# A sample half's Z products put between the prompt half's output products in an S5 and MLP layer

## The chip, the cores and the metric

One Trainium2 chip, all 8 cores, each running the same program on its own part of the batch. The metric is the device time in microseconds of the slowest core. The names used below: PE is TensorE, DVE is VectorE, ACT is ScalarE, POOL is GpSimd, SP is the engine that issues most transfers.

## The reference, cut to what matters

One layer: adaLN, then a token mixer (a bidirectional S5 state-space branch and a pooling branch, gated and merged), then a squared-ReLU MLP. The change touches the S5 branch and the order of the adaLN tiles.

```python
def token_mixer(h, s0_f, s0_b, grid_w, lp):
    z = h @ lp['w_in'] + lp['b_in']
    u_a = z[..., :D_S5]
    u_b = z[..., D_S5:D_S5 + D_POOL]
    ...
    y_f, sf = s5_direction(u_a, s0_f, ..., reverse=False)
    y_b, sb = s5_direction(u_a, s0_b, ..., reverse=True)
    v = jax.nn.gelu(y_f + y_b)
    v = v * jax.nn.sigmoid(v @ lp['w_glu'] + lp['b_glu'])
    ya = v @ lp['w_proj_a']
    yb = pool_mix(u_b, ...) @ lp['w_proj_b']
    merged = jax.nn.sigmoid(g_a) * ya + jax.nn.sigmoid(g_b) * yb
    return merged @ lp['w_out'] + lp['b_out'], sf, sb

# s5_direction: bu = B_bar u; s_t = lam_bar * s_{t-1} + bu_t; y = Re(C s) + D u
```

## The kernel before

Each core holds two halves of 1024 rows: the prompts (hf = 0, four sequences) and the sample (hf = 1, one sequence with a cached state). S5 is worked in chunks of 8 rows. "Z" products give each chunk's contribution to the state (input matrices wz times u), DVE scans the chunks, and "Y" products make the output from the states before each chunk (wy), and from the chunk itself (a block Toeplitz matrix W0R, gathered from the `kern` tensor in HBM). Everything for Z and Y goes through HBM and comes back in eight groups (gb) of eight S5 groups.
Around the change PE works in this order: the prompts' Y products with the prompts' pooling input ("ub") between them; then the sample's Z products with the prompts' pooling between them; then the glu product of the prompts, then "proj" (gates and projections), "out", layer norms, the MLP. The sample's scan runs on DVE between the glu and proj steps and later under the MLP; it starts from the cached state RS.
The four places s5wP hold the inputs of the prompts' Y products and after them those of the sample's Z products. The prompts' W0R is stored to HBM for the sample's Y products, which come much later, under the MLP. Weight tiles come through a ring that POOL's queue fills in one fixed order.

Of the kernel before, what the change touches and what calls it, by code (L numbers as in the profile page):

```python
# [9 lines left out]
ALU = mybir.AluOpType  # L10
# [16 lines left out]

J_BEGIN = (list(range(8)), [0, 1, 2, 3, 8, 9, 10, 11])
# [6 lines left out]
class Dram:  # L35


    def __init__(self, nc):
# [40 lines left out]
        self.w0 = tmp("w0", [128, 64, 128], BF16)  # L79
# [44 lines left out]
def weight_tiles(dr):  # L124
# [4 lines left out]
    t += [(("ada", w), dr.w_ada[w], 4096) for w in range(4, 6)]  # L129
    for hf in range(2):  # L130
        t += [((hf, "glu", w), dr.w_glu[w], 4096) for w in range(2)]
        for w in range(4):
            t += [((hf, "ga", w), dr.w_ga[w], 2048), ((hf, "pa", w), dr.w_pa[w], 2048),
                  ((hf, "gb", w), dr.w_gb[w], 2048), ((hf, "pb", w), dr.w_pb[w], 1024)]
            if hf == 0:
                t += [(("ada", 6 + w), dr.w_ada[6 + w], 4096)]
# [42 lines left out]
def bank_order():  # L179
# [66 lines left out]
    use("ada2", 0, 0, 2)  # L246
    banks, turn = (0, 1, 2, 3, 4, 5, 6, 7), 0
    for gb in range(8):
        use("Y", 0, 2 * gb, 2 * gb + 2)
        use("ub", 0, gb, gb + 1)  # L250
    for gb in range(8):
        use("Z", 1, 4 * gb, 4 * gb + 4)
        pooling(0, gb, gb + 1)
    pooling(0, 8, 9)
    use("gt", 0, 0, 1)
    use("fin", 0, 0, 2)
    for hf in range(2):
        use("glu", hf, 0, 16)
        for p in range(16):
            for j in (0, 2, 1, 3):  # L260
                use("proj", hf, 4 * p + j, 4 * p + j + 1)
            if hf == 0 and p % 4 == 3:
                use("ada2", 0, 2 + p // 4, 3 + p // 4)
# [28 lines left out]
def build_program():  # L292
# [48 lines left out]
    for n in ("ang", "turn", "red", "trig"):  # L341
# [26 lines left out]
           [mp.put("s5wS", [128, 4, 8, 128], BF16, at(108))]]  # L368
    RS = mp.put("RS", [128, 16, 2, 64], F32, at(108))
# [40 lines left out]
    def sems(name, n):  # L410
# [5 lines left out]
    s5w_in, u_out, uz_in = sems("s5w_in", 4), sems("u_out", 3), sems("uz_in", 3)  # L416
    wz_out = sems("wz_out", 4)
    wy_out, k_out, v_out = [sems(n, 2) for n in ("wy_out", "k_out", "v_out")]
    lam_bub_st_in, bmat_in, cmat_in, small_in, ident_in, identb_band_in, cvec_in = [
        sem(n + "_in") for n in ("lam_bub_st", "bmat", "cmat", "small", "ident", "identb_band", "cvec")]  # L420
# [5 lines left out]
    silu_made, ada_tile, mod_made, mod_step, gcol_made, w2_tile = [sem(n) for n in ("silu_made", "ada_tile_used", "mod_made", "mod_step", "gcol_made", "w2_tile_used")]  # L426
# [7 lines left out]
        sem(n) for n in ("vg_made", "mg_step", "hid_made", "hid_made_act", "xa1_made", "xa2_made", "r_made", "f_step", "affine_half", "x1_made", "y_made")]  # L434

# [62 lines left out]
    def sp():  # L498
# [15 lines left out]
        def load_uz(gb):  # L514
# [3 lines left out]
            ld(Uz[gb % 3][:], dr.u[0, gb], uz_in[gb % 3])  # L518

        def load_y(hf, gb):  # L520
# [4 lines left out]
            if hf == 1:  # L525
                ld(sw[:, 3], dr.w0[:, 8 * gb:8 * gb + 8, :], s)
# [3 lines left out]
        def load_z(gb):  # L530
            e.wait_ge(*(full_at("Y", 0, 2 * (gb + 4) + 1) if gb < 4 else full_at("Z", 1, 4 * (gb - 4) + 3)))
            ld(s5w[0][gb % 4][:, 0:2], dr.wz[gb], s5w_in[gb % 4])
            ld(s5w[0][gb % 4][:, 2], dr.u[1, gb], s5w_in[gb % 4])
# [17 lines left out]
        ld(ident[:], dr.c_ident, ident_in)  # L551
# [33 lines left out]
        for gb in range(4):  # L585
            load_y(0, gb)
        for gb in range(8):
            if gb + 4 < 8:
                load_y(0, gb + 4)
            if gb >= 4:  # L590
                load_z(gb - 4)
            store_v(0, gb)
        for gb in range(4, 8):
            load_z(gb)
        e.wait_ge(w0_in, 1024)
        ld(dr.w0, W0R[:], w0_out)
        e.wait_ge(*full_at("Y", 0, 15))
        ld(RS[:, 0], dr.st0, lam_bub_st_in)
        e.wait_ge(*free_at("gt", 0, 0))
        gate_rows = dr.gates.rearrange("k v (j p) -> (k v j) p", p=128)  # L600
        ld(gate_rows[0:32], grow[:], gates_out)
        e.wait_ge(gates_out, 16)
# [4 lines left out]
        e.wait_ge(*full_at("Z", 1, 31))  # L607
        load_gate(0, 0, gate1[0], g1_in)
        load_gate(0, 1, gb1[0], gb1_in)
# [13 lines left out]
        for hf in range(2):  # L623
            if hf == 1:
                e.wait_ge(kept_s, 32)
                e.wait_ge(w0_out, 16)
# [25 lines left out]
            if hf == 0:  # L652
                e.wait_ge(*full_at("proj", hf, 63))
# [35 lines left out]
    def pool():  # L689
# [27 lines left out]
        def load_v(gb):  # L717
            e.wait_ge(v_out[gb % 2], 128 * (gb // 2 + 1))
            e.dma_start(out=vT[0][:, gb, :], in_=dr.v[0, gb].rearrange("p j n -> p (j n)")).then_inc(v_in_q, 16)
# [1326 lines left out]
```

## Time and profile before

| | us |
|---|---|
| median of 3 timed runs | 1288.7 |
| lowest and highest | 1261.31, 1374.15 |
| the profiled execution | 1261.56 |
| span of its slowest core (core 1) | 1260.5 |
| spans of all cores | 1239.4 to 1260.5 |

| engine | busy us | share of the span |
|---|---|---|
| PE | 1030.4 | 82% |
| DVE | 763.6 | 61% |
| ACT | 505.2 | 40% |
| POOL | 293.4 | 23% |

A span is that of one core in the profiled execution. Busy time is summed over the whole span, and says nothing of a single stage; the rows further down are of the stages that the change touches. The granted clock (PEclk) is the share of TensorE's full clock that a core was given in a stretch.

### The profile page before, as it was taken

The page shows a single profiled execution, that of the slowest core. Times are in us where ns is not written, and L with a number is a line of the kernel's source. Part 1 is how long each engine was busy: PE and PEld are TensorE (multiplying, and loading weights), DVE is VectorE, ACT ScalarE, POOL GpSimd, SP SyncE. Part 2 cuts the span into 40 slices and gives each one's busy share as a digit, 9 for nine tenths or more (in the row PEclk, how much of TensorE's full clock was granted, in tenths as well). Part 3 has the DMA queues.
Part 4 walks back from the last instruction along what each step waited for, and adds up shares of the span by engine and source line. Part 5 has one row for each costly group of instructions (what it writes and reads, how often), then busy time and mean ns, then how long its engine had stood idle before and what let it go on. Part 6 is the DMA issues. An engine that isn't in the chain of part 4 may idle for free.

```text
span 1260.5 us, 20881 instructions; the slowest of 8 cores (1239.4 to 1260.5 us)
## 1 busy us (share of the span) xinstructions
PE 1030.4 (82%) x6666; PEld 525.8 (42%) x6666; DVE 763.6 (61%) x1580; ACT 505.2 (40%) x725; POOL 293.4 (23%) x308
## 2 busy tenths in 40 slices
PE   0397259096889997679998979969999799999996
PEld 0364244065434443344443445424444345444443
DVE  7897589913377889867777110557338842361167
ACT  3376478424342221278882101125215474430000
POOL 2487368701002410000006000002063200033000
PEclk9999669589899999799998978989999998999999
DMA  9895657899977688567543785499946516634524
GB/s 210 186 251 157 126 114 195 186 250 265 167 153 147 108 153 195 125 149 137 119 90 91 166 178 147 82 239 230 180 116 122 113 67 152 133 69 115 100 51 84
DMA packets 90731, 186.53 MB, mean 148 GB/s; under 512 B 48320, under 2 KB 54272, under 8 KB 82176
## 3 DMA queue, kind: packets, MB, share of 16 engines
q0 software_dynamic: 15936, 78.42, 37.0%
q1 hardware_dynamic: 58400, 92.94, 26.7%
q10 hardware_dynamic: 16288, 13.83, 3.4%
q8 instruction: 56, 0.92, 0.3%
q14 instruction: 51, 0.42, 0.1%
HBM read 219.29 MB, written 40.08 MB: 206 GB/s over the span
## 4 chain that ended last, share of the span: by engine, by line
PE 46%; DVE 22%; DMA 12%; issue 9%; ACT 4%; POOL 4%; DVEq 1%; SPq 1%; ACTq 0%; POOLq 0%
PE psum L859 22%; PE psum L1156 10%; PE psum L1145 5%; DVE T1S L1779 4%; DMA RS<-st 3%; DVE T1S L1776 3%; POOL W0R L749 2%; DMA vT<-v 2%; DVE RS L1783 2%; PE psum L853 2%; DVE T2S L1777 2%; DMA Cm<-cmat 2%; DMA s5wS<-u 2%; PE psum L953 2%; PE psum L944 2%
## 5 line engine op out<-in xcount | busy, mean ns | idle before, releaser
L859 PE MATMUL psum<-h2T,wring 128*128 128x512 bf16 x1024 | 224.2, 382 | 6.0 <-ACT h2T L1194 6.0
L1156 PE MATMUL psum<-wring,hid 128*128 128x512 bf16 x768 | 174.4, 390 | 7.0 <-ACT hid L1419 4.7
L859 PEld LDWEIGHTS psum<-h2T,wring 128*128 128x128 bf16 x1024 | 100.5, 98 | 128.9 <-issue 10.4
L1918 DVE TENSOR_TENSOR rl<-psum,gate 128x512 f32<-128x512 f32 x32 | 22.1, 691 | 159.7 <-PE psum L1156 147.0
L1156 PEld LDWEIGHTS psum<-wring,hid 128*128 128x128 bf16 x768 | 76.1, 100 | 102.4 <-issue 17.4
L1432 ACT ACTIVATE rl<-psum,bias 128x512 f32<-128x512 f32 x128 | 87.2, 683 | 68.7 <-PE psum L859 63.2
L714 POOL DMA_DIRECT2D wring<-w x32 | 17.1, 535 | 360.6 <-PE psum L859 235.6
L859 PE MATMUL psum<-hTP,wring 128*128 128x512 bf16 x384 | 88.3, 384 | 1.7 <-ACT ZS L1176 1.4
L1900 DVE TENSOR_TENSOR hid<-rl 128x512 bf16<-128x512 f32 x48 | 41.8, 882 | 58.9 <-ACT rl L1432 58.9
L1072 PE MATMUL psum<-vT,wring 128*128 128x512 bf16 x256 | 57.0, 386 | 12.4 <-DMA vT<-v 12.4
L1779 DVE TENSOR_TENSOR T1S<-T1S,T2S 128x128 f32<-128x128 f32 x128 | 58.2, 454 | 13.4
L1478 ACT ACTIVATE sig<-psum,bias 128x512 f32<-128x512 f32 x32 | 22.0, 688 | 99.3 <-PE psum L859 87.7
L1182 ACT ACTIVATE lnsA<-lnsA,epsT 128x1 f32<-128x1 f32 x32 | 8.5, 290 | 128.5 <-DVE lnsA L1926 118.7
L859 PE MATMUL psum<-vgT,wring 128*128 128x512 bf16 x224 | 54.1, 385 | 6.2 <-DVE vgT L1813 6.2
L1145 PE MATMUL psum<-wring,hid 128*128 128x512 bf16 x256 | 57.1, 387 | 2.2 <-DMA wring<-w 2.2
L859 PEld LDWEIGHTS psum<-hTP,wring 128*128 128x128 bf16 x384 | 37.3, 99 | 47.3 <-issue 5.2
L787 POOL TENSOR_TENSOR xj<-xj,gb 128x1024 f32<-128x1024 f32 x16 | 37.7, 2355 | 80.6 <-DMA xj<-xin 51.3
L1866 DVE TENSOR_TENSOR tmpf<-psum,sig 128x512 f32<-128x512 f32 x32 | 22.1, 692 | 48.8 <-PE psum L859 44.0
L841 PE MATMUL psum<-cTb,wring 128*128 128x2 bf16 x384 | 11.3, 164 | 48.7 <-DMA wring<-w_ada 44.7
L1419 ACT ACTIVATE hid<-rl 128x512 bf16<-128x512 f32 x80 | 50.0, 624 | 2.5 <-ACT rl L1432 0.4
L1783 DVE TENSOR_TENSOR RS<-T1S,ZS 128x128 f32<-128x128 f32 x128 | 41.3, 323 | 15.3 <-DVE T1S L1779 5.2
L853 PE MATMUL psum<-ident,xsl 128*128 128x128 f32 x128 | 25.1, 380 | 28.7 <-ACT xsl L1187 20.3
(231 smaller groups left out, 1968.1 us busy)
## 6 DMA issues: line engine op xcount, KB each, us to landing
wring<-w POOLq DMA_DIRECT2D x32, 1024.0 KB, 11.3
wring<-w_ada POOLq DMA_DIRECT2D x12, 1024.0 KB, 16.6
xsl<-xin SPq DMA_DIRECT2D x16, 512.0 KB, 10.5
xj<-xin SPq DMA_DIRECT2D x128, 64.0 KB, 2.4
x1s<-xj SPq DMA_DIRECT2D x16, 512.0 KB, 5.2
xf<-x1s SPq DMA_DIRECT2D x16, 512.0 KB, 10.6
yout<-xf SPq DMA_DIRECT2D x124, 64.0 KB, 15.7
wy<-WYb ACTq DMA_DIRECT2D x16, 256.0 KB, 3.7
```

Of the source, the lines that this page charges most:

```text
L787: e.tensor_tensor(out=xs[hf][tb][:], in0=xs[hf][tb][:], in1=gb[hf][:], op=ALU.add).then_inc(done, 1)
L853: t = e.transpose(b[:, q * 128:(q + 1) * 128], xs[4 * grp + q][:, ct * 128:(ct + 1) * 128], ident[:])
L859: t = e.matmul(b[:], lhsT=wv[:, k, cols], rhs=rhs[:, k, ts], start=(k == 0), stop=(k == nk - 1))
L1072: t = e.matmul(b[:], lhsT=wv[:, k, 128 * mm:128 * mm + 128], rhs=chunked(vT[hf][:, k, :], th), start=(k == 0), stop=(k == 7))
L1145: t = e.matmul(b[:], lhsT=hid[:, 8 * ks + k, tb * 128:(tb + 1) * 128], rhs=wv[:, k, :], start=(ks == 0 and k == 0), stop=(ks == 3 and k == 7))
L1156: t = e.matmul(b[:], lhsT=hid[:, 8 * ks + k, tb * 128:(tb + 1) * 128], rhs=wv[:, k, :], start=(ks == 0 and k == 0), stop=(ks == 3 and k == 7))
L1419: e.activation(out=hid[:, m, th * 512:(th + 1) * 512], in_=rl[hf][it % 4][:], func=AF.Square).then_inc(hid_made_a, 1)
L1432: evicted(e.activation(out=rl[hf][it % 4][:], in_=b[:], func=AF.Relu, bias=b1T[:, m:m + 1], scale=1.0), "w1", hf, it)
L1776: e.tensor_tensor(out=T1S[:], in0=cur, in1=AA[:], op=ALU.mult).then_inc(scan_s, 1)
L1779: e.tensor_tensor(out=T1S[:], in0=T1S[:], in1=T2S[:], op=ALU.add).then_inc(scan_s, 1)
L1783: e.tensor_tensor(out=nxt, in0=T1S[:], in1=zslot(c, 1), op=ALU.add).then_inc(scan_s, 1)
L1900: e.tensor_tensor(out=hid[:, m, th * 512:(th + 1) * 512], in0=r[:], in1=r[:], op=ALU.mult).then_inc(hid_made, 1)
```

## The change

- The sample's Z products of group gb - 1 now follow the Y and ub products of group gb, so all of them lie in the stage of the prompts' Y products; only pooling is left between that stage and glu. The evictions of ACT and DVE follow this order.
- The inputs of the first five groups of Z have five places of their own (s5z) and are loaded before the Y loop; the last three use places of s5wP that Y has left.
- PE uses six PSUM banks in the first half of the Y stage, eight after.
- Of the adaLN weight tiles, 4 and 5 came ahead of the glu tiles; they now come among the proj tiles, and their products, and the first transpose of the gates, in the proj stage (table ADA_P).
- W0R is no longer stored from SBUF ahead of the load of the cached state. 16 transfers from `kern` in HBM to w0 in HBM take its place, issued behind the loads of xj and of the gates. The cached state RS is loaded as soon as Z group 4 is done.
- POOL's load of v group gb into vT also waits for a Z group, as vT lies over the new places.
- The bias step of POOL and a few semaphores follow.

The diff, with small hunks left out:

```diff
--- before.py
+++ after.py
@@ -25,6 +25,8 @@
            ("proj", 11): (7,), ("proj", 13): (8,), ("proj", 15): (9,), ("J", 0): (10,),
            **{("w1", max(3 * b - 27, b - 3)): (b,) for b in range(11, 31)}, ("w1", 64): (31,)}
 
+ADA_AT = ((4, 5), (6,), (7,), (8, 9))
+ADA_P = {1: (0,), 3: (1,), 7: (2,), 11: (3,), 15: (4, 5)}
 J_BEGIN = (list(range(8)), [0, 1, 2, 3, 8, 9, 10, 11])
 J_LAG = (0, 1)
 J_MOD = (7, 10)
@@ -76,7 +78,7 @@
         self.wz = tmp("wz", [8, 128, 2, 8, 128], BF16)
         self.wy = tmp("wy", [8, 128, 2, 8, 128], BF16)
         self.kern = tmp("kern", [8, 128, 2, 240], BF16)
-        self.w0 = tmp("w0", [128, 64, 128], BF16)
+        self.w0 = tmp("w0", [128, 2, 8, 4, 128], BF16)
         self.u = tmp("u", [2, 8, 128, 8, 128], BF16)
         self.v = tmp("v", [2, 8, 128, 8, 128], BF16)
         self.hs = tmp("hs", [128, 8, 1024], BF16)
@@ -126,14 +128,13 @@
     t = [(("ada", w), dr.w_ada[w], 4096) for w in range(4)]
     t += [(("ua", w), dr.w_ua[w], 4096) for w in range(2)]
     t += [((0, "ub"), dr.w_ub[0], 4096)]
-    t += [(("ada", w), dr.w_ada[w], 4096) for w in range(4, 6)]
     for hf in range(2):
         t += [((hf, "glu", w), dr.w_glu[w], 4096) for w in range(2)]
         for w in range(4):
             t += [((hf, "ga", w), dr.w_ga[w], 2048), ((hf, "pa", w), dr.w_pa[w], 2048),
                   ((hf, "gb", w), dr.w_gb[w], 2048), ((hf, "pb", w), dr.w_pb[w], 1024)]
             if hf == 0:
-                t += [(("ada", 6 + w), dr.w_ada[6 + w], 4096)]
+                t += [(("ada", a), dr.w_ada[a], 4096) for a in ADA_AT[w]]
         t += [((hf, "out", w), dr.w_out[w], 4096) for w in range(2)]
         if hf == 0:
             t += [((1, "ub"), dr.w_ub[0], 4096)]
@@ -243,24 +244,29 @@
     ua(1, 3, 6)
     pair("w0", 7)
     ua(1, 6, 8)
-    use("ada2", 0, 0, 2)
-    banks, turn = (0, 1, 2, 3, 4, 5, 6, 7), 0
+    banks, turn = (0, 1, 2, 3, 4, 5), 0
     for gb in range(8):
+        if gb == 4:
+            banks, turn = (0, 1, 2, 3, 4, 5, 6, 7), 0
         use("Y", 0, 2 * gb, 2 * gb + 2)
         use("ub", 0, gb, gb + 1)
+        if gb:
+            use("Z", 1, 4 * gb - 4, 4 * gb)
+    use("Z", 1, 28, 32)
     for gb in range(8):
-        use("Z", 1, 4 * gb, 4 * gb + 4)
         pooling(0, gb, gb + 1)
     pooling(0, 8, 9)
-    use("gt", 0, 0, 1)
     use("fin", 0, 0, 2)
     for hf in range(2):
         use("glu", hf, 0, 16)
         for p in range(16):
             for j in (0, 2, 1, 3):
                 use("proj", hf, 4 * p + j, 4 * p + j + 1)
-            if hf == 0 and p % 4 == 3:
-                use("ada2", 0, 2 + p // 4, 3 + p // 4)
+            if hf == 0:
+                for k in ADA_P.get(p, ()):
+                    use("ada2", 0, k, k + 1)
+                if p == 4:
+                    use("gt", 0, 0, 1)
             if hf == 1 and 8 <= p < 12:
                 use("out", 1, 2 * (p - 8), 2 * (p - 8) + 2)
         use("out", hf, 8 * hf, 16)
@@ -366,6 +372,7 @@
     W0R = mp.put("W0R", [128, 64, 128], BF16, at(32))
     s5w = [[mp.put("s5wP%d" % i, [128, 3, 8, 128], BF16, at(66 + 6 * i)) for i in range(4)],
            [mp.put("s5wS", [128, 4, 8, 128], BF16, at(108))]]
+    s5z = [mp.put("s5z%d" % i, [128, 3, 8, 128], BF16, at(90 + 6 * i)) for i in range(5)] + s5w[0][0:3]
     RS = mp.put("RS", [128, 16, 2, 64], F32, at(108))
     nsT = mp.put("nsT", [64, 8, 128], F32, at(48))
 
@@ -413,17 +420,17 @@
     full, free = sems("bank_full", 8), sems("bank_free", 8)
     w_in = sems("weights_in", NWSEM)
     x_in, x1_out, y_out = sems("x_in", 8), sems("x1_out", 8), sem("y_out")
-    s5w_in, u_out, uz_in = sems("s5w_in", 4), sems("u_out", 3), sems("uz_in", 3)
+    s5w_in, u_out, z_in = sems("s5w_in", 4), sems("u_out", 3), sems("z_in", 5)
     wz_out = sems("wz_out", 4)
     wy_out, k_out, v_out = [sems(n, 2) for n in ("wy_out", "k_out", "v_out")]
-    lam_bub_st_in, bmat_in, cmat_in, small_in, ident_in, identb_band_in, cvec_in = [
-        sem(n + "_in") for n in ("lam_bub_st", "bmat", "cmat", "small", "ident", "identb_band", "cvec")]
+    lam_bub_st_in, bmat_in, cmat_in, small_in, identb_band_in, cvec_in = [
+        sem(n + "_in") for n in ("lam_bub_st", "bmat", "cmat", "small", "identb_band", "cvec")]
     w0_in, w0_out, v_in, v_in_q, hs_out, hs_in, pbs_out, pbs_in, ns_out, gates_out, g1_in, gb1_in, g2_in, ln1_in, ln2_in = [
         sem(n) for n in ("w0_in", "w0_out", "v_in", "v_in_swdge", "hs_out", "hs_in", "pbs_out", "pbs_in", "ns_out", "gates_out", "gate1_in", "gate1_bias_in", "gate2_in", "ln1_in", "ln2_in")]
     su_step, wz_made, angle_made, trig_made, pw_made, pg_made, pz_made, bb_made, md_made = [
         sem(n) for n in ("setup_step", "wz_made", "angle_made", "trig_made", "powers_made", "pg_made", "pz_made", "bb_made", "md_made")]
     g_step, g_made, g_used, wy_made, ln_pool = [sem(n) for n in ("g_step", "g_made", "g_used", "wy_made", "ln_done_pool")]
-    silu_made, ada_tile, mod_made, mod_step, gcol_made, w2_tile = [sem(n) for n in ("silu_made", "ada_tile_used", "mod_made", "mod_step", "gcol_made", "w2_tile_used")]
+    silu_made, ada_tile, mod_made, gcol_made, w2_tile = [sem(n) for n in ("silu_made", "ada_tile_used", "mod_made", "gcol_made", "w2_tile_used")]
     eps_set = sem("eps_set")
     bn_half, bn_done, sd_done, rs_done = [{k: sem(n + k) for k in KINDS} for n in ("bn_half_", "bn_done_", "sd_done_", "rs_done_")]
     nb_done, ln_done = [{k: sem(n + k) for k in ("A", "J2")} for n in ("nb_done_", "ln_done_")]
@@ -432,6 +439,10 @@
     y_forward = sem("y_forward")
     vg_made, mg_step, hid_made, hid_made_a, xa1_made, xa2_made, r_made, f_step, aff_half, x1_made, y_made = [
         sem(n) for n in ("vg_made", "mg_step", "hid_made", "hid_made_act", "xa1_made", "xa2_made", "r_made", "f_step", "affine_half", "x1_made", "y_made")]
+
+    def z_inputs(gb):
+
+        return (z_in[gb], (48, 48, 32, 0, 0)[gb] + 32) if gb < 5 else (s5w_in[gb - 5], 96)
 
     tiles = weight_tiles(dr)
     places = ring_places(tiles)
@@ -515,7 +526,7 @@
             if gb >= 3:
                 e.wait_ge(*full_at("Z", 0, 4 * (gb - 3) + 3))
             e.wait_ge(u_out[gb % 3], 128 * (gb // 3 + 1))
-            ld(Uz[gb % 3][:], dr.u[0, gb], uz_in[gb % 3])
+            ld(Uz[gb % 3][:], dr.u[0, gb], z_in[gb % 3])
 
         def load_y(hf, gb):
             before = gb - (4 if hf == 0 else 1)
@@ -523,14 +534,15 @@
                 e.wait_ge(*full_at("Y", hf, 2 * before + 1))
             sw, s = (s5w[0][gb % 4], s5w_in[gb % 4]) if hf == 0 else (s5w[1][0], s5w_in[0])
             if hf == 1:
-                ld(sw[:, 3], dr.w0[:, 8 * gb:8 * gb + 8, :], s)
+                ld(sw[:, 3].rearrange("p (s g) c -> p s g c", s=2), dr.w0[:, :, gb], s)
             ld(sw[:, 0:2], dr.wy[gb], s)
             ld(sw[:, 2], dr.u[hf, gb], s)
 
         def load_z(gb):
-            e.wait_ge(*(full_at("Y", 0, 2 * (gb + 4) + 1) if gb < 4 else full_at("Z", 1, 4 * (gb - 4) + 3)))
-            ld(s5w[0][gb % 4][:, 0:2], dr.wz[gb], s5w_in[gb % 4])
-            ld(s5w[0][gb % 4][:, 2], dr.u[1, gb], s5w_in[gb % 4])
+            if gb >= 5:
+                e.wait_ge(*full_at("Y", 0, 2 * (gb - 1) + 1))
+            ld(s5z[gb][:, 0:2], dr.wz[gb], z_inputs(gb)[0])
+            ld(s5z[gb][:, 2], dr.u[1, gb], z_inputs(gb)[0])
 
         def store_v(hf, gb):
             for g4 in range(2):
...
@@ -584,29 +596,23 @@
         e.wait_ge(g_step, 64)
         for gb in range(4):
             load_y(0, gb)
+        e.wait_ge(*full_at("w0", 0, 15))
+        e.wait_ge(*full_at("A", 1, 15))
+        for gb in range(5):
+            load_z(gb)
         for gb in range(8):
             if gb + 4 < 8:
                 load_y(0, gb + 4)
-            if gb >= 4:
-                load_z(gb - 4)
+            if 5 <= gb + 1 < 8:
+                load_z(gb + 1)
             store_v(0, gb)
-        for gb in range(4, 8):
-            load_z(gb)
-        e.wait_ge(w0_in, 1024)
-        ld(dr.w0, W0R[:], w0_out)
-        e.wait_ge(*full_at("Y", 0, 15))
+        e.wait_ge(*full_at("Z", 1, 19))
         ld(RS[:, 0], dr.st0, lam_bub_st_in)
-        e.wait_ge(*free_at("gt", 0, 0))
         gate_rows = dr.gates.rearrange("k v (j p) -> (k v j) p", p=128)
-        ld(gate_rows[0:32], grow[:], gates_out)
-        e.wait_ge(gates_out, 16)
 
         def load_gate(hf, kind, dst, s):
             ld(dst[:], dr.gates[kind, hf, :].partition_broadcast(128), s)
 
-        e.wait_ge(*full_at("Z", 1, 31))
-        load_gate(0, 0, gate1[0], g1_in)
-        load_gate(0, 1, gb1[0], gb1_in)
         e.wait_ge(*free_at("fin", 0, 1))
         for ri in range(2):
             for q in range(4):
@@ -623,7 +629,7 @@
         for hf in range(2):
             if hf == 1:
                 e.wait_ge(kept_s, 32)
-                e.wait_ge(w0_out, 16)
+                e.wait_ge(w0_out, 256)
                 for gb in range(8):
                     load_y(1, gb)
                     if gb:
@@ -650,6 +656,17 @@
                 for j in range(8):
                     ld(xj[hf][tb][16 * j:16 * j + 16, :], tile_rows(dr.xin, hf, tb, j), x_in[tb])
             if hf == 0:
+                e.wait_ge(*free_at("gt", 0, 0))
+                ld(gate_rows[0:32], grow[:], gates_out)
+                e.wait_ge(gates_out, 16)
+                load_gate(0, 1, gb1[0], gb1_in)
+                load_gate(0, 0, gate1[0], g1_in)
+                for i in range(2):
+                    e.wait_ge(k_out[i], 64)
+                for i in range(8):
+                    for s in range(2):
+                        ld(dr.w0[16 * i:16 * i + 16, s].rearrange("h b g c -> (b g) h c"),
+                           dr.kern.rearrange("b (g h) s c -> s (b g) h c", h=32)[s, :, 0:16, (7 - i) * 16:(7 - i) * 16 + 128], w0_out)
                 e.wait_ge(*full_at("proj", hf, 63))
                 ld(ln1[0][:], dr.ln1.partition_broadcast(128), ln1_in)
                 ld(hTr[0][:], dr.hs, hs_in)
@@ -716,6 +733,7 @@
 
         def load_v(gb):
             e.wait_ge(v_out[gb % 2], 128 * (gb // 2 + 1))
+            e.wait_ge(*full_at("Z", 1, 4 * (0, 0, 1, 1, 1, 2, 2, 2)[gb] + 3))
             e.dma_start(out=vT[0][:, gb, :], in_=dr.v[0, gb].rearrange("p j n -> p (j n)")).then_inc(v_in_q, 16)
 
         def g_block(sub):
@@ -771,14 +789,14 @@
                 e.dma_start(out=bandS[:].rearrange("p a b -> p (a b)"), in_=dr.c_bands).then_inc(identb_band_in, 16)
                 e.dma_start(out=wpool[:].rearrange("p a b -> p (a b)"), in_=dr.w_pool[0]).then_inc(identb_band_in, 16)
             if sub == 11:
-                load_to(9)
+                load_to(tile_no[0, "glu", 1] + 1)
         e.wait_ge(*free_at("A", 1, 15))
         for blk in range(8):
             gather(blk)
-        load_to(tile_no[0, "glu", 1] + 1)
+        load_to(tile_no[0, "pb", 0] + 1)
         for gb in range(8):
             load_v(gb)
-        load_to(tile_no["ada", 6] + 1)
+        load_to(tile_no["ada", 5] + 1)
 
         def add_bias(hf, xs, gb, second, g_sem, g_count, done, lo, hi):
             e.wait_ge(g_sem, g_count)
@@ -787,9 +805,9 @@
                 e.tensor_tensor(out=xs[hf][tb][:], in0=xs[hf][tb][:], in1=gb[hf][:], op=ALU.add).then_inc(done, 1)
 
         row = 0
-        for i in range(tile_no["ada", 6] + 1, tile_no[0, "w2", 7] + 1):
+        for i in range(tile_no["ada", 5] + 1, tile_no[0, "w2", 7] + 1):
             load_to(i + 1)
-            for key, steps in (((0, "pb", 2), (4, 5)), ((0, "pb", 3), (8, 9, 10, 11)), ((0, "out", 1), (13, 14))):
+            for key, steps in (((0, "pb", 3), (9, 10)), (("ada", 8), (11, 12)), ((0, "out", 0), (13, 14)), ((0, "out", 1), (15, 16))):
                 if i == tile_no[key]:
                     for step in steps:
                         e.wait_ge(mg_step, step)
@@ -907,13 +925,13 @@
 
         def z(hf, gb):
             if hf == 0:
-                e.wait_ge(uz_in[gb % 3], 16 * (gb // 3 + 1))
+                e.wait_ge(z_in[gb % 3], 16 * (gb // 3 + 1))
                 e.wait_ge(*free_at("wz", 0, 2 * gb))
                 e.wait_ge(*free_at("wz", 0, 2 * gb + 1))
                 w, u = WZT[gb % 4], Uz[gb % 3]
             else:
-                e.wait_ge(s5w_in[gb % 4], 64 + 32 * (gb // 4 + 1))
-                w, u = s5w[0][gb % 4], s5w[0][gb % 4][:, 2]
+                e.wait_ge(*z_inputs(gb))
+                w, u = s5z[gb], s5z[gb][:, 2]
             for g4 in range(2):
                 for ri in range(2):
                     j = 4 * gb + 2 * g4 + ri
@@ -933,7 +951,7 @@
                 if hf == 0 and gb % 4 == 0:
                     e.wait_ge(kept_p[gb // 4], 8)
                 sw = s5w[hf][gb % 4 if hf == 0 else 0]
-                e.wait_ge(*((s5w_in[gb % 4], 32 * (gb // 4 + 1)) if hf == 0 else (s5w_in[0], 128 + 48 * (gb + 1))))
+                e.wait_ge(*((s5w_in[gb % 4], 32 * (gb // 4 + 1)) if hf == 0 else (s5w_in[0], 96 + 48 * (gb + 1))))
                 banks, parts = [], []
                 for g4 in range(2):
                     b = fill("Y", hf, 2 * gb + g4)
...
@@ -1043,16 +1061,15 @@
         w0(7)
         for ct in range(6, 8):
             ua(1, ct)
-        ada2(0)
-        ada2(1)
         for gb in range(8):
             y(0, gb, gb + 1)
             ub(0, hT[0], gb, gb + 1)
+            if gb:
+                z(1, gb - 1)
+        z(1, 7)
         for gb in range(8):
-            z(1, gb)
             pooling(0, gb, gb + 1)
         pooling(0, 8, 9)
-        gates(0)
         for ri in range(2):
             b = fill("fin", 0, ri)
             for q in range(4):
@@ -1102,8 +1119,11 @@
                     e.wait_ge(vg_made, 16 * hf + 16)
                 dense("proj", hf, 4 * p + 1, wpa, ms, vgT[hf], ts)
                 dense("proj", hf, 4 * p + 3, wpb, ms, (pbT[0], pbT2)[hf], ts, 4)
-                if hf == 0 and p % 4 == 3:
-                    ada2(2 + p // 4)
+                if hf == 0:
+                    for k in ADA_P.get(p, ()):
+                        ada2(k)
+                    if p == 4:
+                        gates(0)
                 if hf == 1 and 8 <= p < 12:
                     out(p - 8)
             for tb in range(4 * hf, 8):
...
@@ -1398,14 +1418,16 @@
             keep_p(1, blk - 1)
         keep_p(1, 7)
         e.wait_ge(kept_p[1], 8)
-        y(0)
         for gb in range(8):
-            for j in range(4 * gb, 4 * gb + 4, 2):
-                z_out(1, j)
+            y(0, gb, gb + 1)
+            for j in range(4 * gb - 4, 4 * gb, 2):
+                if gb:
+                    z_out(1, j)
+        for j in (28, 30):
+            z_out(1, j)
+        for gb in range(8):
             pooling(0, gb, gb + 1)
         pooling(0, 8, 9)
-        e.wait_ge(*full_at("gt", 0, 0))
-        evicted(copy(grow[:], bank("gt", 0, 0)[0:32, 0:128]), "gt", 0, 0)
         e.wait_ge(*full_at("fin", 0, 1))
         for ri in range(2):
             b = got("fin", 0, ri)
@@ -1481,6 +1503,9 @@
                     e.wait_ge(*free_at("proj", hf, 4 * p - 1))
                 evicted(e.activation(out=sig[hf][1][:], in_=b[:], func=AF.Sigmoid, bias=binT[:, 20 + m:21 + m], scale=1.0), "proj", hf, 4 * p + 2)
                 keep(("proj", p))
+                if hf == 0 and p == 5:
+                    e.wait_ge(*full_at("gt", 0, 0))
+                    evicted(copy(grow[:], bank("gt", 0, 0)[0:32, 0:128]), "gt", 0, 0)
                 if hf == 1 and 9 <= p < 14:
                     j_step(p - 9)
             for s in range(5 * hf, begin[7] + lag + 4):
...
@@ -1743,22 +1768,23 @@
         scales("A", 1, 6)
         scales("A", 1, 7)
         scan_p_rounds(7, 32 + P_LAG)
-        ada2(0)
-        ada2(1)
 
         def gates(i):
             m, bo = ((2, boutT), (5, b2T))[i]
             for k in ((0, 1), (6, 7))[i]:
                 e.wait_ge(*free_at("ada2", 0, k))
             src = modT[:, 8 * m:8 * m + 8, :].rearrange("p j v -> p v j")
-            e.tensor_scalar(out=gcol[:, 2 * i], in0=src, scalar1=1.0 / ALPHA, scalar2=None, op0=ALU.mult).then_inc(mod_step, 1)
-            e.wait_ge(mod_step, i + 1)
+            ch.done(e.tensor_scalar(out=gcol[:, 2 * i], in0=src, scalar1=1.0 / ALPHA, scalar2=None, op0=ALU.mult))
+            ch.ready()
             e.tensor_tensor(out=gcol[:, 2 * i + 1], in0=gcol[:, 2 * i], in1=bo.unsqueeze(1).broadcast_to([128, 2, 8]), op=ALU.mult).then_inc(gcol_made, 1)
 
-        gates(0)
         e.wait_ge(hs_out, 16)
-        ub(0, 0, 8)
-        for j in range(1, 32, 2):
+        for gb in range(8):
+            ub(0, gb, gb + 1)
+            for j in range(4 * gb - 3, 4 * gb, 2):
+                if gb:
+                    z_out(1, j)
+        for j in (29, 31):
             z_out(1, j)
 
         def pooling(hf):
@@ -1804,7 +1830,7 @@
                 if it == at_:
                     last_affine(0, tb)
 
-        e.wait_ge(w0_out, 16)
+        e.wait_ge(*full_at("Y", 0, 15))
         for hf in range(2):
             for it in range(16):
                 m, th = divmod(it, 2)
@@ -1872,8 +1898,10 @@
                 e.tensor_tensor(out=mgT[hf][:, m, th * 512:(th + 1) * 512], in0=tm[0][:], in1=tm[1][:], op=ALU.add).then_inc(mg_step, 1)
                 if hf == 0:
                     scan_steps(12 + 2 * p, 14 + 2 * p)
-                    if p % 4 == 3:
-                        ada2(2 + p // 4)
+                    for k in ADA_P.get(p, ()):
+                        ada2(k)
+                    if p == 3:
+                        gates(0)
                 elif 8 <= p < 13:
                     if p == 8:
                         e.wait_ge(g1_in, 32)
```

## Rows read from the trace of the kernel before

**Rows 1.** Windows, core 1: stretch, length, busy us (x instructions) by engine, PEclk, DMA share, GB/s.
```profile
251.00:293.00 42.00, 41.09 (x386) 26.12 (x388) 5.54 (x12) 12.41 (x18) 3.23 (x6) 0.88 1.01 257
293.00:331.00 38.00, 22.40 (x355) 16.50 (x355) 11.09 (x17) 20.63 (x37) 3.75 (x7) 0.82 1.02 250
...
363.00:461.00 98.00, 97.67 (x528) 45.38 (x529) 78.31 (x170) 29.82 (x40) 25.91 (x22) 0.98 0.73 133
```

**Rows 2.** Waits of PE from 220 to 365 us: total, times, longest.
```profile
PE psum L923 <- DMA s5wP<-u: 12.4, 4, 5.3
PE psum L859 <- DVE vgT L1813: 4.7, 1, 4.7
```

**Rows 3.** Chain that ended last, in order of time (215 to 380 us): start, us, what.
```profile
242.01 9.35 DMA W0R<-kern
...
303.59 32.25 DMA RS<-st
...
363.33 16.74 PE psum L859 x69
```

More of the change, by code:

```diff
@@ L550, in sp @@
         ld(bias[:], dr.bias, small_in)
-        ld(ident[:], dr.c_ident, ident_in)
+        ld(ident[:], dr.c_ident, small_in)
         ld(mask[:], dr.c_mask, small_in)
@@ L1000, in pe @@
         filled(t, "ada1", 0, 0)
-        e.wait_ge(ident_in, 16)
+        e.wait_ge(small_in, 64)
         e.wait_ge(identb_band_in, 16)
@@ L1320, in act @@
         modulated("A", 0, 1, hT[0], sc1p, sh1)
-        e.wait_ge(small_in, 48)
+        e.wait_ge(small_in, 64)
         ua(0, 0)
@@ L1680, in dve @@
         wz_products(0)
-        e.wait_ge(small_in, 48)
+        e.wait_ge(small_in, 64)
         tt(dsum[:], dcol[:, 0], dcol[:, 1], ALU.add)
```

## The prediction

> The change acts between the first Y product of the prompts and the start of proj, on a stretch of the path that sets the end. PE is full while Y and ub run, then for 38 us does the sample's Z products and the pooling at 22.4 us of work [rows 1]; 12.4 us of that stage are waits for Z's inputs, which can't come before Y leaves its places [rows 2]. Both stages move 250 GB/s or more with the DMA engines full. Behind them the cached state takes 32.25 us to land, since it queues behind the 2 MB store of W0R, and DVE starts glu's gating late, so that proj waits another 4.7 us [rows 2, 3].
>
> After: Z's work, about 10 us of the 22.4, is added to the 42 us of Y; five of eight groups are there beforehand. Pooling alone takes some 10 us, bound by evictions. So 80 us become 62, less 18. The state's load no longer trails the store: glu runs at PE's pace, and the 4.7 us go too. Against it: 3.8 MB of Z inputs, at 250 GB/s 15 us of transfer, are asked for while the last gather of W0R is landing (9.35 us already), which may start Y 4 us later [rows 3]. PE's two ada tiles move from idle time into proj, which is full at 97.67 of 98 us, and DVE is nearly full there as well: 2 us [rows 1]. Waits for v, whose stores and loads still share full DMA engines, give back another 3 us. Sum: -18 - 4.7 + 4 + 2 + 3, about -14 us on 1261.6. Nothing after proj changes its length; DVE bounds the layer norms as before.
>
> The strongest way to a slower kernel: the DMA engines bound the Y stage, Z's prefetch holds up the gather and the loads of Y, and the 16 transfers from HBM to HBM in small pieces starve proj's weights, 10 us and more, ending at 1274.
>
> I predict 1248 us, with a range from 1234 to 1274. The chance of faster by over 2% is 0.18, of within 2% 0.76, of slower by over 2% 0.06.

## The result, and the profile after

The change made the kernel slightly slower. After it the median of five runs is 1268.22 us, before it 1261.31 us over five runs (the first three stand in the table above), and the ratio is 1.006 with a 95% interval of 1.0036 to 1.0085: some 7.5 us more, where 14 us less were forecast. A few single runs lie much higher, with the cores of a die at a lower granted clock; the ratio leaves those out.

The profiled execution took 1266.93 us. Its slowest core is core 0, with a span of 1265.8 us; before, it was core 1 with 1260.5 us. The cores of one execution differ by 16 us or more, so below a stage is followed by the median of the eight cores in each profiled execution. The table gives the start of the first or last instruction of a kind, in us from the start of the core.

| median of 8 cores | before | after | difference |
|---|---|---|---|
| first Y product of the prompts | 251.2 | 250.8 | -0.4 |
| last Z product of the sample | 323.0 | 311.4 | -11.6 |
| first glu product | 326.4 | 321.8 | -4.6 |
| first merge step of proj (DVE, mgT) | 367.8 | 356.6 | -11.2 |
| first out product | 460.6 | 455.5 | -5.1 |
| last merge step of proj | 461.0 | 458.4 | -2.6 |
| first product with gate 1 (DVE, tmpr), start of the layer norm stage | 464.8 | 464.1 | -0.7 |
| last product with gate 1, its end | 519.6 | 525.2 | +5.6 |
| first w1 product | 544.5 | 548.9 | +4.4 |
| first Y product of the sample | 701.1 | 705.3 | +4.2 |
| span | 1255.9 | 1260.5 | +4.6 |

So the change is 11 us ahead when proj's results begin to be merged, has lost that at the end of proj, and is 5.6 us behind at the end of the layer norm stage, and that is what the span keeps. The two halves of the story are in different places: less was won ahead of glu than the work allowed, and what was won was spent in proj and out.

The windows of core 0 after the change, cut at its own stages: Y with Z, pooling, glu, proj, out (stretch, length, busy us with instruction counts by engine in the order PE, PE's weight loads, DVE, ACT, POOL, then granted clock, DMA share, GB/s).

```profile
252.00:315.00 63.00, 54.02 (x656) 36.37 (x656) 15.12 (x24) 20.55 (x35) 3.78 (x7) 0.81 0.85 232
315.00:324.00 9.00, 6.94 (x65) 4.61 (x66) 0.07 (x1) 8.62 (x16) 1.07 (x2) 1.00 0.71 153
324.00:352.00 28.00, 28.00 (x132) 12.66 (x131) 21.08 (x63) 14.67 (x21) 0.54 (x1) 1.00 0.53 111
352.00:459.00 107.00, 102.99 (x634) 48.96 (x633) 74.84 (x171) 30.59 (x42) 24.70 (x25) 0.98 0.93 156
459.00:502.00 43.00, 30.91 (x141) 13.25 (x137) 33.42 (x57) 4.80 (x9) 6.24 (x7) 0.84 0.70 163
```

Beside [rows 1] two things stand out. Y and Z together keep PE busy 54.02 of 63 us, so 9 us are idle. And the out stage takes 43 us for 30.91 us of work; before, core 1 took 31.6 (its first out product at 461.8, the next product after out at 493.4).

Both idle stretches of PE were followed by some 5 us at a granted clock of 0.50, the 1.2 GHz level, after it had been 1.00 in the work ahead of them. Here are the two stretches on core 0, the wait first and then what followed it; 5 us at half the clock are an estimated 2.5 us on top of each wait.

```profile
272.00:281.00 9.00, 0.78 (x22) 0.65 (x16) 0.99 (x2) 1.09 (x2) 0.55 (x1) 0.69 0.97 312
281.00:286.00 5.00, 5.00 (x45) 3.85 (x41) 0.69 (x1) 1.68 (x3) 0.54 (x1) 0.50 0.78 196
459.00:471.00 12.00, 2.06 (x21) 0.85 (x17) 8.78 (x17) 0.00 (x0) 4.75 (x4) 0.68 0.98 206
471.00:476.00 5.00, 4.81 (x12) 1.81 (x13) 0.95 (x2) 0.00 (x0) 0.00 (x0) 0.50 0.99 244
```

What PE waited for on core 0 (total, times, longest), the lines that are new against [rows 2]. The wait for Z's inputs is gone, and so is the one for DVE's gating ahead of proj, on every core; three others have come:

```profile
PE psum L1105 <- DMA wring<-w_out: 10.1, 1, 10.1
...
PE psum L941 <- ACT YgP L1293: 8.2, 1, 8.2
...
PE psum L877 <- DMA wring<-w_pb: 3.9, 1, 3.9
```

Every core shows all three: 8.1 to 10.1 us for w_out, 6.7 to 9.4 us for ACT's YgP, 2.0 to 3.9 us for w_pb.

**The wait of 8.2 us in the Y stage.** SP's queue on core 0 in order of time (start, length of the issue, what):

```profile
245.19 5.30 SPq L513 DMA_DIRECT2D s5z<-u  x1
250.54 0.45 SPq L513 DMA_DIRECT2D s5z<-wz  x1
251.03 10.74 SPq L513 DMA_DIRECT2D s5z<-u  x1
261.88 1.85 SPq L513 DMA_DIRECT2D s5wP<-wy  x1
263.77 0.84 SPq L513 DMA_DIRECT2D s5wP<-u  x1
264.76 5.06 SPq L513 DMA_DIRECT2D v<-YgP  x4
```

ACT in the same stretch:

```profile
267.27 1.09 ACT L1196 ACTIVATE ZS<-psum 128x512 bf16<-128x512 f32 x2 [2.42 <-PE psum L942]
279.87 1.09 ACT L1293 ACTIVATE YgP<-psum 128x512 bf16<-128x512 f32 x2 [11.51 <-DMA v<-YgP]
```

The last of the ten issues for five groups of Z inputs held SP for 10.74 us, and only then could SP ask for the first four stores of v, at 264.76; on core 1 before the change it did at 257.8. The chain of waits shows these stores landing 11.04 us after 268.69. ACT has two tiles of Yg, and must know that the first one's store has landed before it writes the third: it stood for 11.51 us, and PE behind it for want of a PSUM bank (a bank of TensorE's output memory, which ACT empties). The Z inputs themselves landed 20.0 to 28.7 us after they were asked for.

**The wait of 10.1 us in the out stage.** PE on core 0 at the end of proj:

```profile
457.57 1.74 PE L859 MATMUL psum<-cTb,wring 128*128 128x2 bf16 x64
459.17 1.89 PE L1105 MATMUL psum<-wring,mgT 128*128 128x512 bf16 x8
471.19 28.85 PE L1105 MATMUL psum<-wring,mgT 128*128 128x512 bf16 x120 [10.14 <-DMA wring<-w_out]
```

POOL's queue there, first before the change (core 1), then after it (core 0):

```profile
436.68 0.54 POOL L714 DMA_DIRECT2D wring<-w_out  x1
437.38 0.53 POOL L714 DMA_DIRECT2D wring<-w_out  x1 [0.17 <-issue]
```

```profile
438.92 0.54 POOL L731 DMA_DIRECT2D wring<-w_out  x1
...
457.41 0.57 POOL L731 DMA_DIRECT2D wring<-w_out  x1 [5.65 <-PE psum L877]
```

The second w_out tile is asked for 20 us later, at the end of proj, and the wait named is PE's: its last product with a tile of the ring. The ring holds 40 KB a partition. Counted through the order of tiles, the second w_out tile lay over `pb 2` and adaLN tile 8 before, which proj has done with by then (`ga`, `pa`, `gb` and `pb` with a number are proj's weight tiles of that quarter). With adaLN tiles 8 and 9 both in the last quarter it lies over `ga 3` and `pa 3`, which are in use until proj's last step. In the same way `gb 1` lands on `ga 0` in the second quarter, and PE waits 3.9 us for `pb 1` behind it.

**Why DVE waits longer in proj.** What DVE waited for most in proj, before (core 1) and after (core 0), in the stretch from 355 to 465 us:

```profile
DVE tmpf L1866 <- PE psum L859: 8.5, 5, 3.9
```

```profile
DVE tmpf L1892 <- PE psum L877: 20.6, 9, 7.0
```

From the first merge step to the last, DVE took 93.2 us before and 101.8 us after, and in between it waited for PE 4.5 us before and 15.6 us after (medians of cores). In the first half of proj PE sets the pace: each of the sixteen steps has 28 products of 216 ns, 6.05 us, where DVE's part takes 4.6 us when nothing delays it, and after the change DVE waited 0.9 to 1.9 us in seven of them on core 0. So a gap in PE's work there is not made up: PE stands for 3.9 us until 381.4, and DVE's next merge step waits 7.0 us.

In the second half DVE has no such waits. POOL's eight bias steps on xj run there, and while one runs, a DVE instruction takes some 2 us longer, which makes a step of DVE 6.6 us, more than PE's 6.05: the scan's `T1S<-T1S,T2S`, 0.29 us otherwise, took 2.82 us beside this one (core 0, after):

```profile
457.71 2.82 DVE L1805 TENSOR_TENSOR T1S<-T1S,T2S 128x128 f32<-128x128 f32 x1
```

```profile
458.00 2.36 POOL L805 TENSOR_TENSOR xj<-xj,gb 128x1024 f32<-128x1024 f32 x1
```

Before, all eight end ahead of proj's last merge step and lengthen DVE's instructions by 16.9 us in all. The change moved them later ("the bias step of POOL"): one now comes behind the last merge step, and 13.8 us lie ahead of it and 2.0 us behind (medians of cores).

**The DMA engines in proj.** The 16 transfers from `kern` to w0 are asked for from 400.63 us on. From 420 to 440 us the engines' share was 0.62 before (core 1) and is 1.01 after (core 0):

```profile
420.00:440.00 20.00, 20.00 (x122) 9.50 (x121) 17.70 (x33) 6.63 (x9) 8.62 (x6) 1.00 0.62 101
```

```profile
420.00:440.00 20.00, 19.92 (x122) 9.49 (x120) 17.90 (x34) 5.12 (x7) 8.68 (x6) 1.00 1.01 154
```

### The profile page after: what moved, and what is told of

Same layout as the page of the kernel before. It is cut to its first block, busy times and chain, and to the rows that moved or that the text cites. A ratio compares the mean times of both kernels' runs of the same rounds, so it can differ in the third digit from the quotient of the medians.

```text
span 1265.8 us, 20909 instructions; the slowest of 8 cores (1249.3 to 1265.8 us)
## 1 busy us (share of the span) xinstructions
PE 1031.3 (81%) x6666; PEld 522.5 (41%) x6666; DVE 766.2 (61%) x1580; ACT 505.0 (40%) x725; POOL 294.4 (23%) x308
## 4 chain that ended last, share of the span: by engine, by line
PE 50%; DVE 20%; DMA 12%; issue 7%; ACT 5%; SPq 5%; DVEq 1%; ACTq 1%; POOL 0%; POOLq 0%
PE psum L877 25%; PE psum L1176 7%; SPq L513 5%; PE psum L1165 4%; PE psum L1105 3%; PE psum L1089 3%; DMA s5wS<-u 3%; DVE RS L1809 2%; DVE T1S L1805 2%; DMA vT<-v 2%; DVE T1S L1802 2%; PE psum L871 2%; DVE T2S L1803 2%; PE psum L971 1%; PE psum L962 1%
## 5 line engine op out<-in xcount | busy, mean ns | idle before, releaser
L1805 DVE TENSOR_TENSOR T1S<-T1S,T2S 128x128 f32<-128x128 f32 x128 | 55.7, 435 | 13.4
L1165 PE MATMUL psum<-wring,hid 128*128 128x512 bf16 x256 | 55.4, 379 | 1.9 <-DMA wring<-w 1.9
L1809 DVE TENSOR_TENSOR RS<-T1S,ZS 128x128 f32<-128x128 f32 x128 | 41.4, 323 | 15.4 <-DVE T1S L1805 5.2
## 6 DMA issues: line engine op xcount, KB each, us to landing
wring<-w_ada POOLq DMA_DIRECT2D x12, 1024.0 KB, 13.2
```

Source lines behind the costliest of these rows:

```text
L1165: t = e.matmul(b[:], lhsT=hid[:, 8 * ks + k, tb * 128:(tb + 1) * 128], rhs=wv[:, k, :], start=(ks == 0 and k == 0), stop=(ks == 3 and k == 7))
L1805: e.tensor_tensor(out=T1S[:], in0=T1S[:], in1=T2S[:], op=ALU.add).then_inc(scan_s, 1)
L1809: e.tensor_tensor(out=nxt, in0=T1S[:], in1=zslot(c, 1), op=ALU.add).then_inc(scan_s, 1)
```

## The experiments

All are the changed kernel with an edit. Ratios are to the kernel before, timed beside it on the same chip; the last two kernels of the table were timed on another chip than the four above them. A difference of two ratios carries both intervals, some 4 us either way, so the stages' medians of the profiled executions stand beside them.

| kernel | ratio, 95% | first glu | first, last merge of proj | last gate-1 product |
|---|---|---|---|---|
| before | 1 | 326.4 | 367.8, 461.0 | 519.6 |
| changed | 1.0060 (1.0036 to 1.0085) | 321.8 | 356.6, 458.4 | 525.2 |
| tiles back, gate tiles ahead of v | 1.0117 (1.007 to 1.0163) | 334.2 | 370.6, 464.6 | 526.4 |
| second w_out tile in its own place | 1.0029 (1.0009 to 1.0049) | 322.5 | 357.4, 458.6 | 520.2 |
| Z loads spread | 1.0002 (0.9983 to 1.0022) | 311.6 | 346.4, 448.9 | 514.5 |
| own place and spread | 0.9982 (0.996 to 1.0004) | 313.2 | 348.0, 450.1 | 511.2 |
| tiles back, v first | 0.9998 (0.9978 to 1.0017) | 325.6 | 360.4, 455.4 | 517.7 |
| tiles back, v first, spread | 0.9925 (0.9897 to 0.9953) | 317.4 | 352.2, 447.6 | 509.9 |

### The adaLN tiles back where they were, the gate tiles asked for ahead of v

```diff
-ADA_AT = ((4, 5), (6,), (7,), (8, 9))
-ADA_P = {1: (0,), 3: (1,), 7: (2,), 11: (3,), 15: (4, 5)}
+ADA_AT = ((6,), (7,), (8,), (9,))
+ADA_P = {3: (2,), 7: (3,), 11: (4,), 15: (5,)}
...
     t += [((0, "ub"), dr.w_ub[0], 4096)]
+    t += [(("ada", w), dr.w_ada[w], 4096) for w in range(4, 6)]
...
+        ada2(0)
+        ada2(1)
         for gb in range(8):
             y(0, gb, gb + 1)
```

POOL's bias steps follow the tiles in this edit too: two stand behind proj's last merge step.

> The changed kernel with the adaLN tiles 4 and 5 and their products back ahead of the glu tiles, and one adaLN tile after each quarter of proj, as before the change; the interleaved Z products, the five places and the late W0R and gate transfers stay. Theory A (the moved tiles push proj's and out's weights onto ring places that are freed late, so that the second w_out tile is asked for only when proj ends): PE's 10.1 us wait for w_out in the out stage is gone, the out stage takes 28 us again in place of 40, and the kernel comes out 9 to 12 us below the changed one, near 1257 us, a ratio of 0.995 to 0.998 to the kernel before. Rival B (the late weights come from full DMA engines, by the 16 transfers from HBM to HBM): the wait for w_out stays at 5 us or more and the time stays within 3 us of the changed kernel's 1268.

Measured: 1.0117, slower than the changed kernel. The wait for w_out is gone on all eight cores, and that for w_pb is at most 1.2 us, as A said, but POOL's queue shows why the rest fails: with the tiles in their old order the first gate tile's place is that of the ub tile, and this edit still asked for it ahead of v.

```profile
316.30 0.53 POOL L733 DMA_DIRECT2D wring<-w_ga  x1 [72.25 <-PE psum L982]
```

All loads of v came after 318 us and glu began at 334.2. The edit brought a wait of its own, so the time says nothing of what A or B costs; of use are only the waits, and that proj's merges took 94.0 us once more.

### The second w_out tile in a place of its own

```diff
+    out1_own = mp.put("own_out0", [128, 16384], BF16, at(88))
...
+                if key == (0, "out", 0):
+                    e.dma_start(out=out1_own[:].rearrange("p (a b) -> p a b", b=2048)[:, ::7], in_=tiles[i + 1][1].rearrange("p (a b) -> p a b", b=2048)).then_inc(w_in[(i + 1) % NWSEM], 16)
```

> The changed kernel with one thing more: the second w_out tile of the prompts goes to 8 KB a partition of its own, asked for right behind the first w_out tile, and not to its ring place; all other tiles keep their places, order and waits. Theory A: the 10.1 us wait is gone, out begins its second product at once, the kernel is 8 to 11 us below the changed one, 1257 to 1260 us, ratio 0.996 to 0.999. Rival B (DMA engines full): the tile lands late all the same and at least 5 us of the wait stay. Rival C (DVE sets the end of this stretch, so PE's wait costs nothing): the wait goes, the time stays at 1268, ratio 1.006.

Measured: 1.0029, about 4 us below the changed kernel by the ratios. On core 0 the tile is asked for at 438.15 and PE waits 3.0 us in place of 10.1:

```profile
PE psum L1112 <- DMA own_out<-w_out: 3.0, 1, 3.0
```

The last gate-1 product comes 5.0 us earlier, though out and proj begin no sooner, so C falls. By the ratios the late place costs about 4 us, half of what A said, and their intervals leave that open by 4 us either way.

B is right in part. A tile in its own place, asked for 21 us before PE was ready for it, is still late on every core, by 3.0 to 5.0 us: it took 24.2 us to land on core 0, where the second w_out tile took 21.4 us on core 1 before the change. The place explains most of the 8 to 10 us; the rest goes with the full DMA engines (a share of 1.01 from 420 to 440 us in this kernel too).

### The loads of Z's inputs spread

```diff
-        for gb in range(5):
-            load_z(gb)
+        load_z(0)
         for gb in range(8):
             if gb + 4 < 8:
                 load_y(0, gb + 4)
-            if 5 <= gb + 1 < 8:
+            if gb + 1 < 8:
                 load_z(gb + 1)
```

> The changed kernel with the loads of Z's inputs spread: one group is asked for before the Y loop, each next one at the head of the loop's next turn, in the same places, where the changed kernel asks for five groups (3.8 MB) at once. Theory D (the five prefetched groups stand in the same queue ahead of the first stores of v, which ScalarE needs to have landed before it may write its third output tile): the 11.5 us wait of ScalarE and PE's 8.2 us behind it are gone or under 3 us, glu starts about 8 us earlier than the changed kernel's 322 us (median of cores), and the kernel is 6 to 9 us below the changed one, near 1261. Rival E (the stage is bound by the bytes that its transfers move): the wait only moves to Z's or Y's inputs and glu starts at 320 us or later.

Measured: 1.0002, 7.3 us below the changed kernel by the ratios. SP asks for the first stores of v at 260.04 on core 0, and the ten issues no longer pile up:

```profile
259.23 0.66 SPq L513 DMA_DIRECT2D s5z<-u  x1
260.04 2.70 SPq L513 DMA_DIRECT2D v<-YgP  x4
```

ACT still waits for v on this core, 6.8 us in all, but in two pieces, and PE behind it 1.5 us in place of 8.2 (0 to 1.5 us on all cores):

```profile
ACT YgP L1292 <- DMA v<-YgP: 6.8, 2, 5.6
```

```profile
PE psum L940 <- ACT YgP L1292: 1.5, 1, 1.5
```

glu begins at 311.6, 10.2 us earlier. The first Y product to glu now takes 62 us (249.6 to 311.6), where it was 71.0. The same bytes are moved in both kernels, so it was what stood ahead of the stores in the queue, as D said, and not their sum, as E did. How much of it is SP being held in an issue (the stores are asked for 4.7 us sooner) and how much their slower landing, no run separates.

### Both edits together

> Both edits together: the second w_out tile in a place of its own, and Z's loads spread. If theories A and D hold and the two costs are in series on the path, their gains add up: 16 to 20 us below the changed kernel, 1248 to 1252 us, ratio 0.989 to 0.993, which is near the predicted time. If one hides behind the other (DVE or the DMA engines set the pace between them), the sum is clearly less than the two single gains, and the time stays at 1256 or above.

Measured: 0.9982, that is 9.8 us below the changed kernel, where the two single gains of 3.9 and 7.3 us add to 11.2. They are additive within the intervals, but the time stays well above the 1248 to 1252 us that was expected: glu begins 13.2 us ahead of the kernel before, and the last gate-1 product only 8.4 us ahead. Proj's merges take 102.1 us in this kernel too. PE still waits for `pb 1` (2.1 to 4.3 us) and for the second w_out tile (2.4 to 5.1 us). The place of w_out is thus not the whole cost of the moved tiles.

### The adaLN tiles back, with v asked for first

The first edit again, with one line changed, so that POOL asks for v before it waits for the gate tiles' places:

```diff
-        load_to(tile_no[0, "pb", 0] + 1)
+        load_to(tile_no[0, "glu", 1] + 1)
         for gb in range(8):
             load_v(gb)
```

> The changed kernel with the adaLN tiles 4 and 5 and their products back ahead of the glu tiles, as in the first such run, but with POOL's queue asking for v before it waits for the places of the first gate tiles (that run had the wait of 72 us ahead of the loads of v, and glu started 12 us late for it). Theory A, now with the whole of the moved tiles' cost (median of cores: proj's DVE steps took 101.8 us with the change and 93.2 before, and the layer norm stage behind it 61.1 and 54.8): proj takes 94 us again, the layer norm stage 55, glu still starts near 322 us, and the kernel is 10 to 14 us below the changed one, 1254 to 1258 us, ratio 0.995 to 0.998. Rival F (proj is longer because it starts earlier, while the transfers of xj, the gates and W0R still run): proj stays at 99 us or more with the tiles back, and the kernel gains at most the 4 us that the place for w_out alone gave.

Measured: 0.9998, 7.8 us below the changed kernel by the ratios, less than the 10 to 14 us expected, as glu begins 3.8 us later than in it and not at 322 us. The edit also moves the places and times at which POOL asks for the gate tiles, and POOL's bias steps. Proj's merges take 95.0 us, not 101.8, and the layer norm stage 55.4, not 61.1. Here is PE on core 3, the slowest of this run: out starts at once, and neither of its tiles is waited for.

```profile
457.61 0.94 PE L861 MATMUL psum<-cTb,wring 128*128 128x2 bf16 x32
458.41 24.33 PE L1109 MATMUL psum<-wring,mgT 128*128 128x512 bf16 x112
```

Rival F falls: xj, the gates and W0R go their new way in this kernel too, with the DMA engines at a share of 1.00 to 1.05 from 420 to 440 us, and proj is short again. DVE's waits for PE between the first and last merge step fall from 15.6 to 9.0 us (before: 4.5). The moved bias steps do not explain it: beside them DVE's instructions are 12.3 us longer ahead of the last merge step and 3.1 us behind it, 15.4 in all, where the changed kernel has 15.8.

### The same with Z's loads spread

> The same kernel with Z's loads spread as well (one group ahead of the Y loop, each next one at the head of the loop's next turn). If the moved adaLN tiles and the batch of Z loads are the two costs, each in series on the path, glu starts near 312 us, proj takes 94 us, and the kernel is some 20 us below the changed one: 1245 to 1250 us, ratio 0.988 to 0.992. If another bound takes over (rival: DVE's sample scan or the transfers set proj's pace once it starts earlier), it is no better than the kernel with both the place for w_out and the spread loads, 1258 us.

Measured: 0.9925 (0.9897 to 0.9953), by the ratios 17 us below the changed kernel and 9.5 us below the kernel before. glu begins at 317.4, not at 312, and the time of 1254.49 us lies above the 1245 to 1250 that were expected. The rival of another bound falls, as the kernel is clearly below 0.9982. The two costs add up, 7.8 us for the tiles and 9.2 us for the loads.

glu begins 5.8 us later than with the tiles left in proj and the loads spread. PE waits for Z's inputs (`s5z<-u`) 0.5 to 6.5 us on the eight cores, where it was 0 to 1.8 us; which transfer holds them up, no run shows.

Behind proj the trace shows where the rest goes. The last merge step is 13.4 us ahead of the kernel before, the first gate-1 product 10.4 us. Between the two lie two of POOL's bias steps, and DVE's instructions beside them are 3.1 us longer on the median core (here core 1: the merge step takes 0.69 us otherwise, the scan step 0.29):

```profile
450.31 1.87 DVE L1903 TENSOR_TENSOR mgT<-tmpf,tmpf 128x512 bf16<-128x512 f32 x1
...
452.68 2.25 DVE L1810 TENSOR_TENSOR T1S<-T1S,T2S 128x128 f32<-128x128 f32 x1
```

```profile
449.25 2.36 POOL L806 TENSOR_TENSOR xj<-xj,gb 128x1024 f32<-128x1024 f32 x1
452.44 2.35 POOL L806 TENSOR_TENSOR xj<-xj,gb 128x1024 f32<-128x1024 f32 x1 [0.82 <-DVE mgT L1903]
```

## Why the prediction was wrong

It said 14 us less, 1248 us; measured were 1268.22 us, 7 us more. The main cause is what was counted as 2 us of work: two adaLN weight tiles moved into proj, where they pushed later weight tiles onto ring places that are freed late. With these tiles and their products put back (POOL's requests for tiles and its bias steps follow them), and the rest of the change kept, the ratio to the kernel before fell from 1.0060 to 0.9998, or 7.8 us, and that although glu began 3.8 us later. The second cause, of nearly the same size, is that five groups of Z inputs were asked for at once: with the same loads spread over the loop, and nothing else touched, the ratio was 1.0002, 7.3 us less than the changed kernel. Each of the two gains is uncertain by some 4 us. Either cost alone eats what the rest of the change brings; with both taken away the kernel took 0.9925 of the time before.

- **"Both stages become 62 us, less 18": wrong in size.** The Z products did fit between the Y products, and their last one came 11.6 us earlier. But from the first Y product to glu it still took 71.0 us, not 62 (median of cores). The 62 us themselves were right: with the loads of Z spread the stretch took just that. A first part of the error is in the reading: the 80 us ran to 331 us, but glu began at 327.4 on that core, and the median of cores had 75.2 us from the first Y product to glu, so 13 us were to be had against 62, and not 18. A second part, 7 to 9 us, is one wait that the change made itself: ten transfers for Z stood in SP's queue ahead of the stores of v, one issue held SP for 10.74 us, ACT waited 11.51 us for the first stores to land before it could reuse a tile, and PE 8.2 us behind it, after which it ran 5 us at a granted clock of 0.50. The forecast had seen the 3.8 MB as a delay to W0R's gather (4 us), and asked nothing about the stores behind them in the same queue. The gather was not late: the first Y product came at 250.8 us, where it had come at 251.2. The 3 us for waits for v did not come as such either: on no core did PE wait for v ahead of glu.
- **The order of the queue.** The trace's order is plain: stores asked for at 264.76 us, behind that queue, had landed at 279.7. The Trainium skill, page "DMA: Bandwidth & Descriptors", section "Queues, rings and completion order", says that on each DMA engine the descriptors of one queue are consumed in the order of its ring. The trace agrees with that, and the spread loads, 7.3 us faster with the same bytes, do as well; what SP's long issue adds to it is not separated.
- **"The load of the cached state no longer trails the store, 4.7 us go": right.** DVE's first scan step, and with it the gating of glu, came at 326.4 us where it had come at 338.1, proj's first merge step 11.2 us earlier, though glu began only 4.6 us earlier. PE's wait for the gating ahead of proj, 4.7 us on the slowest core before, is gone on every core.
- **"PE's two adaLN tiles move into proj: 2 us": the step that failed.** The PE work is indeed 2 x 0.94 us. What was left out is that a weight tile takes 8 KB of a ring of 40 KB. Two more tiles among proj's push the later ones onto places that are freed later: PE waited 3.9 us for a tile of proj's second quarter (`pb 1`), and the second w_out tile was asked for at 457.41 us (core 0) where it had been at 437.38 (core 1), so that PE stood for 10.1 us at the start of out. The first gap falls where PE sets proj's pace, so DVE's merge steps, which sum the two gated branches in proj, took 101.8 us where they had taken 93.2. From proj's first merge to the end of the layer norm stage it is 17 us more than before; with the tiles back 11 of them are gone. With the w_out tile alone given its own place about 4 us of the time came back; with the tiles back, 7.8.
- **"Nothing after proj changes its length": wrong,** by the same cause: the layer norm stage took 61.1 us where it had been 54.8, and 55.4 with the tiles back.
- **The strongest way to a slower kernel** was named as transfers that bound the Y stage and small transfers of W0R that starve proj's weights, ending at 1274 us. The time was near that, but in the main for another reason. The W0R transfers ran in the kernel with the tiles put back too, and its proj was short. The weights were late for want of a place. A part of this rival is there all the same: with those transfers the DMA engines are full in proj (a share of 1.01 after 0.62 from 420 to 440 us), and the second w_out tile in a place of its own, asked for in time, still kept PE waiting 3.0 to 5.0 us.

With both causes taken away 9.5 us were won, not 14. In that kernel proj's last merge is 13.4 us ahead of the kernel before, and the last product with gate 1, the end of the layer norm stage, 9.7 us. Of these 4 us the trace places 3.1: two of POOL's eight bias steps, all of which ran inside proj before, now run between the last merge and the first product with gate 1 (the start of the layer norm stage), and DVE's instructions beside them take 1.87 and 2.25 us in place of 0.69 and 0.29. The forecast had no term for the moved bias steps. No run puts them back alone, nor was the change of the tiles made alone on the kernel before.

## What to carry to other kernels

When a tile joins a ring, write down which tile each later one now lies over and when that one is freed: the cost of a moved tile is in its followers' places, and can be several times its own work (7.8 us for 2 here). When loads are asked for early, look at what stands behind them in the same queue, stores above all whose landing frees a buffer; ask for each group one turn ahead rather than for all at once. A gap of 4 us on the engine that sets a stage's pace, PE in the first half of proj here, is not made up by the others. And when work of POOL is moved, look at what DVE does beside it.

## What the runs showed that was not expected

- An issue on SP can itself take long: 10.74 us for one of 256 KB, and 5.30 us for another, with 6 to 7 MB asked for in the 11 to 17 us ahead of them; with the loads spread none of SP's loads between 235 and 260 us took over 1 us to issue.
- POOL's bias step (128x1024 f32, 2.35 us) and DVE's instructions beside it: in every kernel here each of the eight steps fell on exactly one DVE instruction that grew by some 2 us, and no other DVE instruction of proj grew, 0.29 us to 2.25 or 2.82 us for a 128x128 step of the scan. The sum over the eight is 15 to 17 us of DVE's time in every kernel.
- A stage's mean share of the DMA engines hides the place that matters. After the change the stage of Y and Z ran at 0.85 and 232 GB/s, but within it, while PE stood, at 0.97 and 312 GB/s: the engines were busy with Z's inputs, and what ACT and PE waited for was a small store behind them in the queue.
- The cores of one execution end 16 to 34 us apart, in step with their granted clocks (0.934 with 1231.3 us, 0.917 with 1265.2 us in one kernel), so that the slowest core alone is a poor witness for a change of 7 us. The medians of eight cores' stages moved with the timed ratios to within some 6 us.
